# A transformer chain on one Trainium2 core: half of the tiles turned inside the next stage's first chunk, at two borders

**Profiler page.** One profiled execution on the slowest core, in us unless ns is written; L12 is line 12 of the kernel. 1 busy time (PEld: TensorE's weight loads), 2 busy tenths in 40 slices (PEclk: granted clock), 3 DMA queues, 4 the chain that ended last, 5 costly groups with the idle time before them and its releaser, 6 DMA issues.

```text
span 1608.1 us, 25361 instructions
## 1 busy us (share of the span) xinstructions
PE 1573.2 (98%) x8810; PEld 1344.2 (84%) x8810; DVE 1248.2 (78%) x1828; ACT 996.0 (62%) x1406; POOL 102.4 (6%) x110
## 2 busy tenths in 40 slices
PE   9999999999999999999999999999999999999998
PEld 9887888878878889868888898868788887878887
DVE  6756888878798887866888886456788887878887
ACT  6576665675676656666666655444666666666664
POOL 0031000000000001340000042000100000000000
PEclk9999999999999999999999999999999999999999
DMA  9434455543645554443555555524555554345553
GB/s 344 153 111 171 181 188 203 183 174 115 239 162 186 195 192 158 165 151 131 183 201 184 189 190 191 195 105 158 183 195 183 185 180 183 140 149 186 185 198 135
DMA packets 43393, 285.44 MB, mean 177 GB/s; under 512 B 5280, under 2 KB 5408, under 8 KB 10688
## 3 DMA queue, kind: packets, MB, share of 16 engines
q1 hardware_dynamic: 40592, 274.96, 47.7%
q0 software_dynamic: 2736, 9.60, 1.8%
HBM read 282.43 MB, written 1.05 MB: 176 GB/s over the span
## 4 chain that ended last, share of the span: by engine, by line
PE 80%; DVE 12%; ACT 5%; issue 3%; DMA 0%; SPq 0%; POOL 0%; DVEq 0%
PE bank L2263 21%; PE bank L2266 10%; PE bank L2162 7%; PE bank L2163 7%; PE bank L2164 7%; PE bank L2112 4%; PE bank L2113 4%; PE bank L2114 4%; DVE w_lo L1230 3%; PE bank L2059 3%; PE bank L2060 3%; PE bank L2061 3%; DVE arena L1527 2%; DVE arena L1513 1%; DVE arena L1510 1%
## 5 line engine op out<-in xcount | busy, mean ns | idle before, releaser
L2263 PE MATMUL bank<-h_both,w_hi 128*128 128x512 f32 x1760 | 554.7, 396 | 10.3 <-DVE arena L1510 6.2
L2266 PEld LDWEIGHTS bank<-h_both,w_lo 128*128 128x128 f32 x1760 | 330.6, 188 | 77.6
L1230 DVE TENSOR_TENSOR w_lo<-raw,w_hi 128x2048 fp32r<-128x2048 f32 (+3 forms) x133 | 289.9, 2180 | 104.3 <-ACT w_hi L698 103.6
L2266 PE MATMUL bank<-h_both,w_lo 128*128 128x256 f32 x1760 | 346.0, 278 | 0.0
L698 ACT ACTIVATE w_hi<-raw 128x2048 fp32r<-128x2048 f32 (+3 forms) x135 | 245.1, 1816 | 100.6 <-PE bank L2164 37.3
L2263 PEld LDWEIGHTS bank<-h_both,w_hi 128*128 128x128 f32 x1760 | 271.6, 189 | 17.6 <-issue 8.2
L1547 DVE TENSOR_TENSOR w_lo<-raw,w_hi 128x2048 fp32r<-128x2048 f32 x120 | 274.1, 2284 | 0.0
L2162 PE MATMUL bank<-w_hi,h_both 128*128 128x512 f32 x632 | 247.9, 392 | 4.2 <-DVE h_both L1541 4.2
L2163 PE MATMUL bank<-w_lo,h_both 128*128 128x512 f32 x632 | 246.2, 390 | 0.0
L2164 PE MATMUL bank<-w_hi,h_both 128*128 128x512 f32 x632 | 246.1, 389 | 0.0
L919 ACT ACTIVATE w_hi<-raw 128x2048 fp32r<-128x2048 f32 x120 | 228.4, 1904 | 0.0
(11 more groups left out here) (236 smaller groups left out, 1858.0 us busy)
## 6 DMA issues: line engine op xcount, KB each, us to landing
raw<-wstream SPq DMA_DIRECT2D x252, 1024.0 KB, 4.8
raw<-wstream SPq DMA_DIRECT2D x8, 256.0 KB, 3.9
raw<-wstream SPq DMA_DIRECT2D x4, 512.0 KB, 8.1
arena<-dilated_bias POOLq DMA_DIRECT2D x8, 256.0 KB, 4.8
arena<-conv_rows POOLq DMA_DIRECT2D x2, 1024.0 KB, 4.7
arena<-window_bias POOLq DMA_DIRECT2D x4, 512.0 KB, 6.0
raw<-wstream SPq DMA_DIRECT2D x4, 384.0 KB, 3.5
cst<-consts SPq DMA_DIRECT2D x1, 1088.0 KB, 11.9
```

What stands on the lines that cost most here:

```text
L1230: nc.vector.tensor_tensor(w_lo[:, s, 0:w], raw[:, s, 0:w], w_hi[:, s, 0:w].bitcast(F32), ALU.subtract)\
L2263: nc.tensor.matmul(halves(up_banks(a)[:, m, :]), w[m][0], h_both[:, kt, :, :], start=kt == 0, stop=kt == 7, skip_group_check=True)
L2266: last = nc.tensor.matmul(up_banks(a)[:, m, 0:S], w[m][1], h_hi[:, kt, :], start=False, stop=kt == 7, skip_group_check=True)
```

**Timings so far.**

- median of 3 runs: 1610.09 us (1609.86 to 1610.27)
- profiled execution: 1610.04 us, of which the traced span is 1608.1 us
- PE busy: 1573.2 us, 98% of the span
- DVE busy: 1248.2 us, 78%
- ACT busy: 996.0 us, 62%
- granted TensorE clock, mean: 0.999

**Computes.**

```python
y = y @ w_o[l]
x = x + _rmsnorm(y, norm_mix_post[l])          # end of stage mix
h = _rmsnorm(x, norm_ffn_pre[l])               # start of stage ffn0
u = _dwconv(h @ w_up[l], conv_w[l], conv_b[l])
...
y = (jax.nn.gelu(g, approximate=True) * v) @ w_down[l]
x = x + _rmsnorm(y, norm_ffn_post[l])          # end of stage ffn0
...
h = rmsnorm(x, norm1_g[i])                     # start of stage conv0
a, gt = jnp.split(h @ w_in + b_in, 2, axis=-1)
```

**Modification.** At the two borders PE now turns only tiles 0 to 3 ahead of the next stage. Tiles 4 to 7 are turned inside its first chunk: in ffn0 before the step `kt == 3` of `up(0, ...)`, in conv0 between `w_in(0, 0)` and `w_in(1, 1)`. DVE makes the weighing of the last piece before the third addition, and the last addition (`last_add`) moves behind the first two low parts. ACT makes the squares of the first two pieces behind the first four high parts and not ahead of them.

```diff
-            def prenorm(c0, gain, by_row=True, then=None, columns=False, row=stat):
+            def prenorm(c0, gain, by_row=True, then=None, columns=False, row=stat, behind=False):
                 if c0:
                     split_hi(c0 + 1, second=True)
-                    x_squares((0, 1))
+                    if not behind:
+                        x_squares((0, 1))
                     for n in range(4):
+                        if behind and n == 2:
+                            x_squares((0, 1))
                         k["turned"] += 1
...
-            def prenorm(gain, c0, squared=False, by_row=True, then=None, columns=False):
+            def prenorm(gain, c0, squared=False, by_row=True, then=None, columns=False, behind=None):
...
                             nc.vector.scalar_tensor_tensor(lo, src, gain(t), hi, ALU.mult, ALU.subtract).then_inc(hlo_done, 1)
+                        if n == 0 and behind:
+                            behind()
                     split_lo(c0 + 1, second=True)
...
                 add(0)
                 add(1)
+                weighted(3)
                 add(2)
-                weighted(3)
-                add(3)
                 k["post"] += 4
                 k["whole"] += 3
+
+            def last_add():
+
+                q = ORDER[3]
+                dve.wait_ge(post_step, k["post"])
+                nc.vector.scalar_tensor_tensor(x_piece(q), xs_piece(q), tok_y[:, q // 2:q // 2 + 1], x_piece(q),
+                                               ALU.mult, ALU.add).then_inc(x_ready, 1)
...
-            def turn():
-
-                for n in range(4):
+            def turn(pieces=range(4)):
+
+                for n in pieces:
...
                     for kt in range(8):
+                        if ahead and kt == 3:
+                            ahead()
                         if wait_h is not None:
                             pe.wait_ge(hlo_done, wait_h + kt + 1)
...
                 if k["x"]:
-                    turn()
+                    turn(range(2) if name in ("ffn0", "conv0") else range(4))
...
-                    ffn(c0)
+                    ffn(c0, (lambda: turn(range(2, 4))) if name == "ffn0" else None)
...
                     w_in(0, 0)
+                    if name == "conv0":
+                        turn(range(2, 4))
                     w_in(1, 1)
```

More of the change, by code:

```diff
@@ L993, in _ @@
                     then = lambda: tables_of(ACT.Silu)
-                prenorm(c0, lambda t: pcol(*pre_gain(name, t)), not name.startswith("conv"), then, name == "nat", row_bank(name))
+                prenorm(c0, lambda t: pcol(*pre_gain(name, t)), not name.startswith("conv"), then, name == "nat", row_bank(name), name in ("ffn0", "conv0"))
                 if name == "mix":
@@ L1548, in loop_split @@
                                             ALU.subtract).then_inc(lo_done, 1)
-                prenorm(gain, c0)
+                prenorm(gain, c0, behind=last_add if k["ffn"] == 0 else None)
                 up_norm(0, 0)
@@ L1717, in _ @@
                     j = int(name[4:])
-                    prenorm(gain, c0, by_row=False)
+                    prenorm(gain, c0, by_row=False, behind=last_add if name == "conv0" else None)
                     k["conv"] += 1
@@ L2247, in turn_outputs, with ffn, up @@
                 last.then_inc(y_turned, 1)
-            def ffn(c0):
+            def ffn(c0, ahead):
                 T0 = k["ffn"] * FT
-                def up(t, a, c, slot_c, wait_h=None, between=None):
+                def up(t, a, c, slot_c, wait_h=None, between=None, ahead=None):
                     pe.wait_ge(lo_done, c + 1)
@@ L2274, in down @@
                     down_chunk(c, slot_c, 10 if last_ else 8, first, last_, [(ulo_done, i * 2 + (T0 + 1 + a)) for a in range(2)])
-                up(0, 0, c0, c0, wait_h=k["hlo"])
+                up(0, 0, c0, c0, wait_h=k["hlo"], ahead=ahead)
                 up(1, 1, c0 + 1, c0 + 1, between=lambda: root_row(bank[DOWN0]))
```

**Outcome.** The edit hardly moved the run time (+0.48%).

The changed kernel takes **1618.28 us** (median of 5 executions, 1617.89 to 1618.93); the kernel before, run beside it, 1610.09 us (1609.86 to 1610.71). The ratio is 1.0048, 95% interval 1.0037 to 1.0060: slower by 8 us. The profiled execution took 1617.89 us, 7.85 more than that of before.

What follows compares the result with a forecast made beforehand. PE was taken to bound the kernel (80% of the chain of waits), so its delays in the first two chunks are paid in full: 1.21 + 4.75 = 5.96 us on 1610.04 gives 1616.0 us, range 1614.2 to 1618.6.

Steps and rivals of the forecast that it cites:

- the forecast's own case: Both borders' delays, 1.21 and 4.75 us, without any clock loss: 1616.0 us, own range 1615.4 to 1616.8, chance 62%.
- the rival of the slower PE: Behind the 4.5 us wait before `w_in(1, 1)`, PE runs slower, losing 2.2 us: 1618.2 us; chance 25%.
- One of the prediction's own signs of being wrong: Wrong if PE's wait at the second border is under 2 us, granted clock falls behind it, or distance shrinks between 345 and 400.
- First gap not won: Between PE's first transposes and the next stage, both borders: idle 1.01 us instead of 0.96, released by a low part.
- First border, +1.21: In ffn0, `up(1)` waits for DVE's second-chunk low part and starts at 148.31 instead of 147.10, 1.21 us later.
- Second border, +4.75: In conv0, `w_in(1, 1)` waits for DVE's second-chunk low part and starts at 344.98 instead of 340.23, 4.75 us later.
- The chain of 5.55 us: From the second half's transposes through ACT's high parts, DVE's four low parts and second-chunk low part to PE's second chunk: 5.55 us.
- Nothing won back: Behind `w_in(1, 1)`, nothing beyond the 4.75 us is lost, and none regained while PE is busy, up to 394.
- The rival that part is swallowed: Behind 394, where PE waits by itself, up to 1.7 us of the delay is taken back: 1614.3 us; chance 6%.
- not slower: Second chunk's low part is ready before the second half is turned: +0.6 and +1.3 us, 1611.9 us; chance 7%.

**Why the prediction was right, and the step that was mis-sized.**

The sign, the places and the chain through DVE held: 1616.0 was forecast, 1618.28 measured. That is inside the stated range but near its upper end, and outside the 1615.4 to 1616.8 given to the forecast's own case; the range reached that far only because it took in most of the rival of the slower PE. One of the prediction's own signs of being wrong came true too: the granted clock fell behind the wait.

- *First gap not won*: right. The idle time of 1.10 us has the predicted releaser; 1.01 was forecast. DVE's first low part starts as forecast, 1.57 us behind the transposes (138.62 to 140.19); the 0.1 lies between that start and PE's, 0.63 where 0.53 was forecast.
- *First border, +1.21*: 1.22 at `up(1)` (1.31 less the 0.09 before it), 1.30 at the next border. PE waits 0.31 us for the fifth tile's low part, as worked out (0.30); in front of `up(1)` it waits 0.32, where some 0.6 was forecast, since `up(0)` ended later than forecast. The start of `up(1)` is set by DVE and came as forecast. ACT's `rs_row` has 1.06 us in hand, forecast nearly 1.
- *Second border, +4.75*: 4.75 (6.14 less 1.39). PE idle 4.38 us, forecast 4.5; the second chunk's low part was forecast for 342.65, and 342.65 + 1.39 is the 344.04 of the trace. The chain of 5.55 us measured 5.41 to 5.43 wherever PE waits for its end, and the transposes stand 0.1 later than forecast: the two offset each other.
- *Nothing won back*: right, 7.85 us from `w_in(2, 2)` to the end. The rival that part is swallowed is refuted by that. The rival *not slower* is refuted by the waits for `w_lo`; and the run that gives it what it needs, the chunk's low part early, still takes 1614.4, not 1611.9.
- *PE slows down behind its long wait*: this rival, with 25%, is what happened. **The step that failed is "I take zero for the forecast, as the wait is short beside the start's and the rows show no drop".** The term measured 1.71 us in the profiled execution and some 2.4 with that border alone, 0.13 of which stay when the wait is filled; the earlier trace rows had given 2.2, and 1618.2 with it. My reason was no reason: rows of a kernel in which PE never waits longer than 1.1 us can't tell what follows a wait of 4.5. And the rows had not been taken to the end of the trace, where the granted clock falls some 2 us behind the last matmul. The only row behind a long idleness was the start's, and it had the right size; whether the start is slow for the same cause isn't shown, since the clock column reads 1.00 there.

The Trainium skill, page "TensorE: Matmul & The Clock Gate", Part 1 (the HAM clock gate), which the prediction weighed, agrees with the trace at this border: idle 4.38 us, then 0.53 of the clock, then full speed.

Of the change's three parts the split turn is the one on which every wait in the traces rests; the moved squares are worth nothing by themselves. What the moved weighing and addition are worth alone wasn't tried.

**What to carry to other kernels.**

When a wait is moved, follow the engine that the next-but-one step needs: here DVE's queue held a chunk's low part behind work that could only start after PE's moved transposes, so each microsecond by which they moved beyond the slack of about 1 us was lost. Fill a gap with work whose inputs are already there, and leave the chain's start where it is. And where a change makes a wait longer than any in the trace, price what follows it by the nearest row behind an idle stretch, not by rows without one.

**What the runs showed of the hardware.**

- TensorE's granted clock fell to about 0.5 behind 4.38 and 4.39 us without a matmul, and came back 3.5 and 4.85 us after PE had gone on. In the trace of the changed kernel the column reads 1.00 until PE goes on. In that of the second border alone it falls within the wait: the last matmul before it ends at 340.67, the column reads 1.00 up to 343.0, 0.57 from there to 343.5 and 0.50 behind that, and PE goes on at 345.07. At the end of the trace of before it falls 2.2 us behind the last matmul, at that of the changed kernel not in the 4.2 us that are left. So the idle time ahead of a fall differs. In the two traces with a wait of 1.65 us at the second border it stayed at 1.00.
- It fell without a long wait too, in some executions only: in nat behind gaps of at most 0.95 us among small matmuls (1.25 and 1.12 us lost in the two traces that show it), and once at the first border behind gaps of 0.69 and 1.11 us (1.56 lost; PE had made only transposes from 135.44 on). The stretch in nat has the same gaps in the trace of before, where the clock stays at 1.00, and five other traces have the two gaps at the first border without a fall. The Trainium skill, page "TensorE: Matmul & The Clock Gate", section "A second HAM failure mode: psum-queue depth-cycling", says that many very short pauses of PE can make its clock alternate too; the stretch in nat fits that in part, with one fall and not an alternation, the first border with its two gaps less so, and why one execution falls and another doesn't stays open.
- This is probably most of the spread between executions of one kernel: of the 64 of before that ran beside the three sets, 15 took over 1611 us, 12 of them with a mean granted clock of 0.998, which none of the other 49 shows. A mean of 0.999 tells nothing: the fall at the end of the trace suffices for it. No place in these executions was seen, so this is an inference.
